# Four moves in the order of GpSimd's and ScalarE's work in a two-block fp32 transformer kernel: a weight sum, a group of DRAM copies, two roundings

## The chip, the cores and the metric

The kernel runs on one core of a Trainium2 chip. The metric is the device time of one execution in microseconds: median of 3 runs of the kernel before 1394.61 us (1393.09 to 1395.91).

## The reference, cut to what matters

A first block of two layers (a retention layer, then multi-head latent attention), each with a residual and a layer norm, is followed by a second block (neighbourhood attention, pooling, an MLP). All is fp32, 512 tokens of width 1024. The change lies in the second layer of the first block:

```
q = (rms_norm(q_lat) @ w_uq)            # 16 heads: 128 plain + 64 rotated columns
k_nope, v = split(lat @ w_up)           # lat: shared latent of width 512
p = softmax(causal(q_nope @ k_nope.T + rope(q_rope) @ k_rope.T) * scale)
o = p @ v                               # one head
y = (concat(o) * silu(gate)) @ w_out    # gate = x @ part of w_in, w_out: 2048 x 1024
x = layer_norm(ALPHA * x + y)
```

## The kernel before

**Three products for one.** An fp32 product is made of three matmuls on rounded operands: every operand is split into a rounded part (`whi`, `xhi`, ..., made on ScalarE) and the remainder (`wlo`, `xlo`, ..., the difference, made on GpSimd or VectorE). A weight panel passes from DRAM into one of two buffers `stage`, is rounded, gets its remainder, and is then read by TensorE. `split_hi` and `split_lo` do this half by half; the semaphore `w_lo` counts finished remainders, and SyncE (SP), which issues nearly all panel loads, waits for it before it overwrites a buffer.

**Pairs.** The attention runs over 8 pairs of heads, pair 0 to pair 7. A pair has four panels: M0+4i (queries), M0+4i+1 (keys and values), M0+4i+2 and M0+4i+3 (the gate, whose block product is built from seven smaller ones; `gate_sums` and `fourth_sum` add panel slots for it). TensorE's order in a pair: queries, keys, values, scores of head 0, gate products from the third panel, transposes, scores of head 1, a gate product from the fourth panel (`gate_block(x_b21, p + 3, ...)`), values of head 0, transposes, two more gate products, values of head 1. ScalarE and VectorE write their pairs out in the order in which they execute, and an instruction whose semaphore is not there holds up all behind it.

**Sums of weight panels in DRAM.** The output projection of the retention layer (AO), that of the attention layer (BO) and the MLP's last product (DN) are seven-product schemes too. Three of the seven need sums of weight panels. Such a sum is made in DRAM: ScalarE's queue copies a panel into `tsum` (`copy_blocks`, semaphore `t_copy`), and GpSimd's queue adds another to it with an accumulating DMA (`sum_step`, `up_sum`, semaphore `t_sum`). GpSimd issues these between the remainders of the pairs. A sum made of sums waits until those have landed: `sum_step(DN, 11)` waits for 35 landed sums, and so for `sum_step(DN, 10)`, issued right before it.

**The output projection BO** has 14 steps d = 0..13 of two per product. Its panels go through the same buffers and a third. SP loads d = 0 and 1 plainly; d = 2 and 3 are sums, and `seven_load` lets SP wait for 36 landed sums before d = 2 (`BO.ready` is 36), that is for all up to `sum_step(DN, 11)`. SP's order there is: loads d = 0, d = 1, three blocks of head outputs into `bT`, wait for the last pair's gate products, loads d = 2 and d = 3, store of pair 7's outputs, wait for its landing, the fourth `bT` block, `xres`, loads d = 4 and on. Each of these waits holds up all that follow it.

Names of the trace: `wlo` at L861 is GpSimd's `split_lo`, at L895 GpSimd's `weights_lo(BO, 0)`; L869 the sums; `whi` at L1714 ScalarE's `split_hi`; L1717 any other copy or rounding; L1763 `copy_blocks`; L709 SP's `seven_load`, L708 its wait for sums, L767 the `bT` loads, L729 the stores; L651 to L653 the three matmuls of a product; `grow` at L3005 the last step of VectorE's rotation.

Of the kernel before, what the change touches and what calls it, by code (L numbers as in the profile page):

```python
# [33 lines left out]
USED = 4 * HA  # L34
# [21 lines left out]
PAN = 2048  # L56
# [22 lines left out]
BO = Seven(2, 14, 14, END + 8, 8, (36, 36, 36, 36), ((2, 3), (4, 5), (6, 7), (0, 1), (2, 3), (4, 5), (6, 7)))  # L79
# [58 lines left out]
def program(nc, t, out):  # L138
    with ExitStack() as ctx:
# [258 lines left out]
        m_ws, m_k, m_u = a_s, a_qkhi, a_dec  # L398
# [436 lines left out]
        def _(pool):  # L835
# [35 lines left out]
            def sum_step(st, i, copies, base):  # L871

                k, g = divmod(i, st.dq)
                if k == 0:
                    add_to_sum(st, 0, g, block_panel(st, 2, g), copies[0], 0)
                elif k == 1:
                    add_to_sum(st, 2, g, block_panel(st, 3, g), copies[0], 0)
                elif k == 2:
                    add_to_sum(st, 1, g, sum_panel(st, 0, g), copies[1], base + i)
                else:  # L880
                    add_to_sum(st, 3, g, sum_panel(st, 1, g), copies[1], base + i)
# [7 lines left out]
            def weights_lo(st, d):  # L889

                hi, lo = seven_parts(st, d)
                for b in range(2):
                    r = slice(b * PAN // 2, (b + 1) * PAN // 2)
                    pool.wait_ge(d_thi, 2 * (st.at + d) + b + 1)
                    pool.tensor_tensor(lo[:, r], seven_stage(st, d)[:, r], hi[:, r].bitcast(F32), ALU.subtract  # L895
                                       ).then_inc(d_tlo, 1)
# [45 lines left out]
            for k in range(4 * PAIRS):  # L942
                split_lo(M0 + k, PANEL if k % 4 == 0 else PAN)
                m = 3 * (k // 4) + k % 4
                if k % 4 == 2:
                    fourth_sum(k // 4)
                if k == 2:
                    pool.wait_ge(t_h, USED + 4)
                    pool.tensor_tensor(x_t4[1], xsum[:, 3], x_t4[0].bitcast(F32), ALU.subtract).then_inc(t_l, 1)
                if k % 4 == 3:  # L950
                    continue
                if m < 3:
                    up_sum(1, m)
                elif m == 3:
                    up_sum(1, 3)
                if 5 <= m < 13:
                    sum_step(BO, m - 5, (28, 28), 16)
                elif m >= 13:
                    sum_step(DN, m - 13, (36, 44), 24)
                if m == 23:  # L960
                    sum_step(DN, 11, (36, 44), 24)
                if k == 0:
                    gate_sums()
            weights_lo(BO, 0)
            pool.wait_ge(w_lo, 2 * (L0 + 2))
            for p in range(L0 + 2, L0 + 6):
                split_lo(p)
# [738 lines left out]
        def _(act):  # L1706
# [9 lines left out]
            def copy(dst, src, signal, scale=1.0):  # L1716
                act.activation(dst, src, ACT.Copy, scale=scale).then_inc(signal, 1)  # L1717
# [41 lines left out]
            def copy_blocks(st, *which):  # L1759

                for i in which:
                    for g in range(st.dq):
                        act.dma_start(sum_panel(st, i, g), block_panel(st, (0, 3, 2, 1)[i], g)).then_inc(t_copy, 16)  # L1763
# [281 lines left out]
            def pairs(it, last=False):  # L2045
                for s in range(2):
                    n = 8 * it
                    p = M0 + 4 * s

                    def c(per, k):  # L2050
                        return 2 * per * it + (per * s + k)


                    split_hi(p + 1, m_g, c(4, 4), PAN, n)
                    act.wait_ge(m_q, c(3, 2))
                    copy(qn_hi[:, 0, :], bank[4][:, :], m_qhi)
                    if (it, s) == (0, 0):
                        act.wait_ge(t_s, USED + 4)
                        copy(x_t4[0], xsum[:, 3], t_h)
                    act.wait_ge(m_qr32, c(1, 1))  # L2060
                    for e in range(2):
                        f = slice(ROPE * e, ROPE * e + ROPE)
                        copy(qr[f, e, :], rtmp[f, 0, :], m_qhi)
                    act.wait_ge(m_q, c(3, 3))
                    copy(qn_hi[:, 1, :], bank[5][:, :], m_qhi)
                    def gate_hi():
                        act.wait_ge(m_ws, c(4, USED + 3))
                        split_hi(p + 2, m_q, c(3, 3), PAN, n)

                    if (it, s) == (0, 0):  # L2070
                        gate_hi()
                    for m in range(2):
                        act.wait_ge(m_kv, c(4, m + 1))
                        copy(kn_hi[:, m, :], bank[m][:, :], m_kvhi)
                    for m in range(2):
                        if m == 1 and (it, s) != (0, 0):
                            gate_hi()
                        act.wait_ge(m_kv, c(4, m + 3))
                        copy(vb_hi[:, 2 * m:2 * m + 2, :].rearrange("p t n -> p (t n)"), bank[2 + m][:, :], m_kvhi)

                    def exps(e):
                        for i, q in enumerate(Q_ORDER):
                            w = (q + 1) * P
                            at = q * (q + 1) // 2 * P
                            act.wait_ge(m_nb, c(8, 4 * e + i + 1))
                            act.activation(prob[:, at:at + w], bank[4 + q][:, 0:w], ACT.Exp, scale=-1.0,  # L2086
                                           bias=sm[:, 1, 4 * e + q:4 * e + q + 1],
                                           accum_out=sm[:, 2, 4 * e + q:4 * e + q + 1]).then_inc(m_exp, 1)

                    def turned(e, b):  # L2090
                        w = (512, 384, 384)[b]
                        act.wait_ge(m_t, c(6, 3 * e + b + 1))
                        copy(pt_hi[:, (0, 512, 896)[b]:(0, 512, 896)[b] + w], bank[1 + e + b][:, 0:w], m_pthi)

                    def tanh(m, r, src):
                        act.wait_ge(m_st[m], 32 * it + (16 * s + 16))
                        act.activation(gt[:, m, r], src, ACT.Tanh, scale=0.5).then_inc(m_th, 1)

                    def next_hi(b):
                        act.wait_ge(m_g, c(4, 6))  # L2100
                        if last and s == 1:
                            if b == 0:
                                weights_hi(BO, 0)
                        else:
                            split_hi(p + 4, None, 0, PANEL, n, (b,))

                    exps(0)
                    act.wait_ge(m_g, c(4, 5))
                    act.wait_ge(m_gt, c(3, 3))
                    copy(gate_kept[:, 0:SEQ], bank[1][:, :], m_k)  # L2110
                    act.wait_ge(m_ws, c(4, USED + 4))
                    split_hi(p + 3, m_kv, c(4, 4), PAN, n)
                    if (it, s) == (0, 0):
                        act.wait_ge(t_l, USED + 4)
                    for b in range(3):
                        turned(0, b)
                    exps(1)
                    next_hi(0)
                    for b in range(3):
                        turned(1, b)  # L2120
                    act.wait_ge(m_u, c(5, USED + 4))
                    tanh(0, first_t, bank[0][:, first_t])
                    tanh(0, second_t, gate_kept[:, 0:HALF])
                    next_hi(1)
                    if last and s == 1:

                        act.wait_ge(bld[0], 32)
                        operand_hi(BO, 0)
                    act.wait_ge(m_u, c(5, USED + 5))
                    tanh(1, slice(0, SEQ), gate_kept[:, HALF:])  # L2130
                    for d in range(16):
                        if (1, 2, 4, 5)[d // 4] == 2 * it + s:
                            if d % 8 == 0:
                                act.wait_ge(t_copy, 16 * (29 + d))
                            act.dma_start(sum_panel(DN, (0, 2, 1, 3)[d // 4], d % 4),
                                          block_panel(DN, (0, 2, 3, 1)[d // 4], d % 4)).then_inc(t_copy, 16)

            act.wait_ge(t_copy, 16 * 21)
            copy_blocks(BO, 0, 1, 2, 3)
            for it in range(PAIRS // 2):  # L2140
                pairs(it, it == PAIRS // 2 - 1)
            act.wait_ge(bld[1], 32)
# [1366 lines left out]
```

## Time and profile before

| | us |
|---|---|
| median of 3 runs | 1394.61 |
| profiled execution | 1388.88 |
| its span | 1387.0 |
| TensorE matmul busy | 1355.6 |
| VectorE busy | 1081.8 |
| ScalarE busy | 767.8 |
| GpSimd busy | 355.4 |

The profiled execution is 5.73 us below the median; its span leaves out 1.9 us of it. TensorE is busy nearly throughout, so what other engines do costs time only where TensorE's idle time can be traced to it, or where a chain of loads and remainders keeps up with TensorE so closely that it decides when the next product may start.

### The profile page before, as it was taken

How to read it: one execution, taken by the hardware profiler on the slowest of the kernel's cores; microseconds unless marked ns; L12 is line 12 of the kernel's file. 1: busy time of each engine (PE TensorE's matmuls, PEld its weight loads, DVE VectorE, ACT ScalarE, POOL GpSimd, SP SyncE). 2: the span in 40 equal slices, each digit the busy share in tenths (PEclk: the TensorE clock that was granted, in tenths of full speed). 3: DMA queues.
4: the chain of work that ended last, by engine and by line, in shares of the span. 5: the costliest groups of instructions: out<-in, count | busy, mean ns of one | idle time of the engine just before them, and what ended most of it. 6: DMA issues, size and time to landing. Idle time of an engine off the chain costs nothing.

```text
span 1387.0 us, 19933 instructions
## 1 busy us (share of the span) xinstructions
PE 1355.6 (98%) x7596; PEld 1180.2 (85%) x7596; DVE 1081.8 (78%) x1751; ACT 767.8 (55%) x1233; POOL 355.4 (26%) x189
## 2 busy tenths in 40 slices
PE   9999999999999999999999979999999999999998
PEld 7788888888788888998899868777888999998887
DVE  7979697889967866766676668946786898889895
ACT  5453635466545544554455346657865665666554
POOL 2050514110135544645364320024304000000000
PEclk9999999999999999999999989999999999999999
DMA  6458575476378938785877688354122576456552
GB/s 267 175 167 240 193 211 166 149 270 212 123 230 215 309 93 261 236 252 147 264 217 238 168 286 313 126 203 136 63 95 76 160 194 180 145 183 212 190 191 104
DMA packets 55485, 265.65 MB, mean 192 GB/s; under 512 B 5744, under 2 KB 10480, under 8 KB 30576
## 3 DMA queue, kind: packets, MB, share of 16 engines
q1 hardware_dynamic: 38592, 166.71, 33.8%
q0 software_dynamic: 5760, 41.95, 15.5%
q10 hardware_dynamic: 11056, 55.97, 11.0%
q8 instruction: 47, 0.77, 0.2%
q14 instruction: 30, 0.25, 0.1%
HBM read 255.70 MB, written 92.80 MB: 251 GB/s over the span
## 4 chain that ended last, share of the span: by engine, by line
PE 69%; DVE 17%; DMA 6%; ACT 3%; issue 2%; POOL 2%; SPq 0%; DVEq 0%; ACTq 0%; POOLq 0%
PE bank L651 20%; PE bank L653 20%; PE bank L652 20%; PE bank L1494 3%; DVE wlo L2414 3%; DMA stage<-in_w 2%; POOL wlo L861 2%; PE bank L1381 2%; DVE wlo_a L2414 1%; DMA v_spill<-v_tok 1%; DMA tsum<-tsum 1%; DVE xlo L2414 1%; DMA bT<-o_spill 1%; DVE xres L2476 1%; PE bank L1409 1%
## 5 line engine op out<-in xcount | busy, mean ns | idle before, releaser
L861 POOL TENSOR_TENSOR wlo<-stage,whi 128x1024 fp32r<-128x1024 f32 (+2 forms) x84 | 202.9, 2449 | 397.7 <-ACT whi L1714 311.3
L1717 ACT ACTIVATE whi<-stage 128x1024 fp32r<-128x1024 f32 (+2 forms) x155 | 148.2, 1002 | 108.9 <-PE bank L653 91.6
L2414 DVE TENSOR_TENSOR wlo<-stage,whi 128x1024 fp32r<-128x1024 f32 (+1 forms) x133 | 152.9, 1179 | 11.7 <-ACT whi L1717 11.7
L651 PE MATMUL bank<-xhi,whi 128*128 128x256 f32 (+1 forms) x428 | 134.7, 315 | 10.5 <-POOL wlo L861 7.7
L652 PE MATMUL bank<-xlo,whi 128*128 128x256 f32 (+1 forms) x428 | 133.6, 312 | 0.0
L653 PE MATMUL bank<-xhi,wlo 128*128 128x256 f32 (+1 forms) x428 | 133.6, 312 | 0.0
L1714 ACT ACTIVATE whi<-stage 128x1024 fp32r<-128x1024 f32 (+2 forms) x90 | 89.4, 1035 | 22.7 <-issue 16.2
L651 PEld LDWEIGHTS bank<-xhi,whi 128*128 128x128 f32 x428 | 80.9, 189 | 16.4 <-POOL wlo L861 7.9
L652 PEld LDWEIGHTS bank<-xlo,whi 128*128 128x128 f32 x428 | 81.0, 189 | 5.0
L653 PEld LDWEIGHTS bank<-xhi,wlo 128*128 128x128 f32 x428 | 81.0, 189 | 5.0
L651 PE MATMUL bank<-whi,xhi 128*128 128x512 f32 (+1 forms) x204 | 78.4, 384 | 1.0 <-POOL wlo L861 0.6
L653 PE MATMUL bank<-whi,xlo 128*128 128x512 f32 (+1 forms) x204 | 77.3, 379 | 0.0
L652 PE MATMUL bank<-wlo,xhi 128*128 128x512 f32 (+1 forms) x204 | 77.2, 378 | 0.0
L910 POOL TENSOR_TENSOR wlo<-stage,whi 128x1024 fp32r<-128x1024 f32 x12 | 30.1, 2528 | 107.7 <-ACT whi L1717 107.7
L1717 ACT ACTIVATE whi<-oT 128x1024 fp32r<-128x1024 f32 x34 | 34.1, 1053 | 37.8 <-DVE oT L2875 17.9
L2086 ACT ACTIVATE prob<-bank,sm 128x512 f32<-128x512 f32 (+1 forms) x64 | 33.2, 524 | 29.6 <-DVE sm L3085 29.6
L651 PE MATMUL bank<-ql_hi,whi 128*128 128x512 f32 x120 | 47.1, 393 | 0.6 <-POOL wlo L861 0.6
L653 PE MATMUL bank<-ql_hi,wlo 128*128 128x512 f32 x120 | 46.7, 390 | 0.0
L652 PE MATMUL bank<-ql_lo,whi 128*128 128x512 f32 x120 | 46.7, 389 | 0.0
L651 PEld LDWEIGHTS bank<-whi,xhi 128*128 128x128 f32 x204 | 38.3, 188 | 9.1 <-POOL wlo L861 1.5
L2414 DVE TENSOR_TENSOR wlo_a<-stage,whi_a 128x1024 fp32r<-128x1024 f32 x38 | 45.7, 1219 | 0.0
L653 PEld LDWEIGHTS bank<-whi,xlo 128*128 128x128 f32 x204 | 38.3, 188 | 7.0
(533 smaller groups left out, 4396.5 us busy)
## 6 DMA issues: line engine op xcount, KB each, us to landing
stage<-in_w SPq DMA_DIRECT2D x63, 1024.0 KB, 4.9
tsum<-in_w ACTq DMA_DIRECT2D x32, 1024.0 KB, 12.0
stage<-tsum SPq DMA_DIRECT2D x32, 1024.0 KB, 4.8
tsum<-in_w POOLq DMA_DIRECT2D x16, 1024.0 KB, 10.5
tsum<-tsum POOLq DMA_DIRECT2D x16, 1024.0 KB, 9.7
stage<-in_w SPq DMA_DIRECT2D x24, 512.0 KB, 6.2
stage<-in_w SPq DMA_DIRECT2D x8, 1152.0 KB, 5.7
usum<-in_w POOLq DMA_DIRECT2D x8, 1024.0 KB, 10.8
```

Source lines behind the costliest of these rows:

```text
L651: pe.matmul(dst, a_hi, b_hi, start=start, stop=False, skip_group_check=onto)
L652: pe.matmul(dst, a_hi, b_lo, start=False, stop=False, skip_group_check=onto)
L653: return pe.matmul(dst, a_lo, b_hi, start=False, stop=stop, skip_group_check=onto)
L861: pool.tensor_tensor(lo[:, to], stage[p % 2][:, r], hi[:, to].bitcast(F32), ALU.subtract).then_inc(w_lo, 1)
L910: pool.tensor_tensor(lo[:, r], a_staged(h, j)[:, r], hi[:, r].bitcast(F32), ALU.subtract).then_inc(g_plo, 1)
L1381: last = pe.matmul(bank[4 + q][:, 0:w], left, right, start=i == 0, stop=i == 4)
L1409: last = pe.transpose(dst[min(kt, 2)][:, at:at + P], prob[:, src:src + P], ident[:, :])
L1494: last = pe.matmul(bank[m][:, :], left[:, k, m * P:(m + 1) * P], right[:, k, :], start=i == 0, stop=i == 23)
L1714: act.activation(parts(p)[0][:, to], stage[p % 2][:, r], ACT.Copy).then_inc(w_hi, 1)
L1717: act.activation(dst, src, ACT.Copy, scale=scale).then_inc(signal, 1)
L2086: act.activation(prob[:, at:at + w], bank[4 + q][:, 0:w], ACT.Exp, scale=-1.0, bias=sm[:, 1, 4 * e + q:4 * e + q + 1], accum_out=sm[:, 2, ...
L2414: dve.tensor_tensor(dst, src, hi.bitcast(F32), ALU.subtract).then_inc(signal, 1)
```

## The change

Four edits. (1) GpSimd: `sum_step(DN, 11)` goes from the third panel of pair 7 to a place behind the remainders of pair 7's fourth panel and of BO's first panel. (2) ScalarE: the eight copies for BO, ahead of pair 0, go into pair 0, behind the rounding of its third panel. (3) ScalarE, pair 0: that rounding (`gate_hi`) goes ahead of the copies of the rotated queries. (4) ScalarE, every pair: the second half of the next pair's query panel (`next_hi(1)`) is rounded ahead of the first two tanh.

```diff
@@ gpsimd
                 elif m >= 13:
                     sum_step(DN, m - 13, (36, 44), 24)
-                if m == 23:
-                    sum_step(DN, 11, (36, 44), 24)
                 if k == 0:
                     gate_sums()
             weights_lo(BO, 0)
+            sum_step(DN, 11, (36, 44), 24)
             pool.wait_ge(w_lo, 2 * (L0 + 2))
@@ scalar, pairs
                     copy(qn_hi[:, 0, :], bank[4][:, :], m_qhi)
+                    def gate_hi():
+                        act.wait_ge(m_ws, c(4, USED + 3))
+                        split_hi(p + 2, m_q, c(3, 3), PAN, n)
+
                     if (it, s) == (0, 0):
                         act.wait_ge(t_s, USED + 4)
                         copy(x_t4[0], xsum[:, 3], t_h)
+                        gate_hi()
+                        act.wait_ge(t_copy, 16 * 21)
+                        copy_blocks(BO, 0, 1, 2, 3)
                     act.wait_ge(m_qr32, c(1, 1))
                     for e in range(2):
                         f = slice(ROPE * e, ROPE * e + ROPE)
                         copy(qr[f, e, :], rtmp[f, 0, :], m_qhi)
                     act.wait_ge(m_q, c(3, 3))
                     copy(qn_hi[:, 1, :], bank[5][:, :], m_qhi)
-                    def gate_hi():
-                        act.wait_ge(m_ws, c(4, USED + 3))
-                        split_hi(p + 2, m_q, c(3, 3), PAN, n)
-
-                    if (it, s) == (0, 0):
-                        gate_hi()
                     for m in range(2):
@@
                     for b in range(3):
                         turned(1, b)
+                    next_hi(1)
                     act.wait_ge(m_u, c(5, USED + 4))
                     tanh(0, first_t, bank[0][:, first_t])
                     tanh(0, second_t, gate_kept[:, 0:HALF])
-                    next_hi(1)
@@
-            act.wait_ge(t_copy, 16 * 21)
-            copy_blocks(BO, 0, 1, 2, 3)
             for it in range(PAIRS // 2):
```

GpSimd's program at the end of pair 7, both kernels in one: `wlo` at L861 with 1024 columns twice are the remainders of the third panel, those with 1024 and 512 of the fourth, L895 that of BO's first panel, `tsum` the sums.

```order
 L861 TENSOR_TENSOR wlo<-stage,whi 128x1024 x2
 L853 TENSOR_TENSOR stage<-stage 128x512
-L869 DMA tsum<-tsum 128x2048 x2
+L869 DMA tsum<-tsum 128x2048
 L861 TENSOR_TENSOR wlo<-stage,whi 128x1024
 L861 TENSOR_TENSOR wlo<-stage,whi 128x512
 L895 TENSOR_TENSOR wlo<-stage,whi 128x1024 x2
+L869 DMA tsum<-tsum 128x2048
 L861 TENSOR_TENSOR wlo<-stage,whi 128x1024 x8
```

The second of the two sums now follows four remainders that stood behind it.

ScalarE's program at the start of pair 0, before: `ql_hi` is the last work ahead of the pair, `whi` 128x1024 the rounding of a panel (first the second panel, later the third), `qr` the rotated queries.

```order
205 L1717 ACTIVATE ql_hi<-bank,cols 128x512 x6
206 L1763 DMA tsum<-in_w 128x2048 x8
207 L1714 ACTIVATE whi<-stage 128x1024 x2
208 L1717 ACTIVATE qn_hi<-bank 128x512
209 L1717 ACTIVATE xhi<-xsum 128x4x256
210 L1717 ACTIVATE qr<-grow 64x512 x2
```

The same place after:

```order
205 L1716 ACTIVATE ql_hi<-bank,cols 128x512 x6
206 L1713 ACTIVATE whi<-stage 128x1024 x2
207 L1716 ACTIVATE qn_hi<-bank 128x512
208 L1716 ACTIVATE xhi<-xsum 128x4x256
209 L1713 ACTIVATE whi<-stage 128x1024 x2
210 L1762 DMA tsum<-in_w 128x2048 x8
```

The eight copies stand three groups of instructions later, with the third panel's rounding ahead of them and the rotated queries behind them.

## Rows read from the trace of the kernel before

**Rows 1.** The page, busy time of TensorE in the whole span
```profile
PE 1355.6 (98%) x7596; PEld 1180.2 (85%) x7596; DVE 1081.8 (78%) x1751; ACT 767.8 (55%) x1233; POOL 355.4 (26%) x189
```
**Rows 2.** Waits of TensorE, 428 to 850 us: total, times, longest us
```profile
PE bank L651 <- POOL wlo L861: 8.3, 2, 7.7
...
PE bank L1381 <- DVE kn L2414: 1.0, 1, 1.0
```
**Rows 3.** The chain that ended last, whole span: start, us, what
```profile
789.87 11.21 DMA tsum<-tsum
...
819.96 8.36 DMA o_spill<-gt
...
838.76 1.23 DVE wlo L2414
```
**Rows 4.** Timeline of GpSimd, pairs 6 and 7: start, us, what, idle before
```profile
746.86 3.83 POOL L861 TENSOR_TENSOR wlo<-stage,whi 128x1024 fp32r<-128x1024 f32 x2 [0.28 <-ACT whi L1714]
...
801.64 0.84 POOL L869 DMA_DIRECT2D tsum<-tsum  x1 [10.95 <-DMA tsum<-tsum]
...
805.72 4.99 POOL L895 TENSOR_TENSOR wlo<-stage,whi 128x1024 fp32r<-128x1024 f32 x2
```
**Rows 5.** Timeline of ScalarE, end of pair 7 and start of BO
```profile
790.97 1.57 ACT L1714 ACTIVATE whi<-stage 128x1024 fp32r<-128x1024 f32 x2
...
798.92 2.00 ACT L1717 ACTIVATE whi<-stage 128x1024 fp32r<-128x1024 f32 x2
...
824.61 2.01 ACT L1717 ACTIVATE whi_a<-stage 128x1024 fp32r<-128x1024 f32 x2 [1.19 <-DMA stage<-tsum]
```
**Rows 6.** Timeline of TensorE, end of pair 7 and BO's steps 0 and 4
```profile
804.89 0.58 PE L651 MATMUL bank<-xhi,whi 128*128 128x256 f32 x1 [7.66 <-POOL wlo L861]
...
818.59 0.50 PE L651 MATMUL bank<-whi,br_hi 128*128 128x512 f32 x1 [1.84 <-DVE br_lo L2414]
...
840.48 0.39 PE L651 MATMUL bank<-whi,br_hi 128*128 128x512 f32 x1
```
**Rows 7.** Busy time of a stretch: engines, TensorE's granted clock, DMA share, GB/s
```profile
804.00:808.00 4.00, 3.11 (x13) 3.06 (x14) 0.00 (x0) 0.00 (x0) 4.00 (x3) 0.50 0.99 199
```
**Rows 8.** Timeline of SP's queue, 802 to 816 us
```profile
806.54 1.57 SPq L767 DMA_DIRECT2D bT<-o_spill  x3
814.93 0.81 SPq L709 DMA_DIRECT2D stage<-tsum  x2
```
**Rows 9.** Waits of SP's queue, 800 to 830 us
```profile
SPq L709 <- PE bank L653: 5.4, 1, 5.4
...
SPq L708 <- DMA tsum<-tsum: 1.4, 1, 1.4
```
**Rows 10.** The page, panel loads from `tsum` by SP, median us to landing
```profile
stage<-tsum SPq DMA_DIRECT2D x32, 1024.0 KB, 4.8
```
**Rows 11.** The sum issued at 801.64 us alone: time to landing
```profile
DMA to landing us min/median/max: 7.9/7.9/7.9
```
**Rows 12.** The sum issued at 717.81 us alone, beside four copies: time to landing
```profile
DMA to landing us min/median/max: 16.2/16.2/16.2
```
**Rows 13.** Timeline of ScalarE and its queue, pair 0
```profile
444.94 2.74 ACTq L1763 DMA_DIRECT2D tsum<-in_w  x4
447.78 2.01 ACT L1714 ACTIVATE whi<-stage 128x1024 fp32r<-128x1024 f32 x2 [3.13 <-issue]
...
461.55 1.29 ACT L1717 ACTIVATE qr<-grow 64x512 fp32r<-64x512 f32 x2 [9.33 <-DVE grow L3005]
```
**Rows 14.** Timeline of VectorE, pair 0
```profile
449.34 2.54 DVE L3005 TENSOR_TENSOR grow<-grow 128x512 f32<-128x512 f32 x1
...
460.82 0.69 DVE L3005 TENSOR_TENSOR grow<-grow 128x512 f32<-128x512 f32 x1
```
**Rows 15.** Timeline of GpSimd, pair 0
```profile
448.92 5.25 POOL L861 TENSOR_TENSOR wlo<-stage,whi 128x1024 fp32r<-128x1024 f32 x2 [7.05 <-ACT whi L1714]
...
470.78 2.63 POOL L949 TENSOR_TENSOR xlo<-xsum,xhi 128x1024 fp32r<-128x1024 f32 x1
```

## The prediction

> **What bounds the kernel now.** I read the page's busy times first: TensorE is busy for 1355.6 of 1387.0 us [rows 1], so the change can win little but what TensorE waits for. The list of TensorE's waits between 428 and 850 us, where all four edits lie, has next: 8.3 us for GpSimd's remainders in two waits, one of 7.7 us (the other is then 0.6 us), and 1.0 us for VectorE's remainder of the keys [rows 2]. The long one ends at 804.89 us [rows 6]. Third, the chain that ended last shows what stands behind it: a sum of panels of 11.21 us, then remainders, later a store of head outputs (8.36 us), panel loads, and VectorE's remainder of that panel at 838.76 us, from where it runs on through VectorE [rows 3]. TensorE begins the step that needs this remainder at 840.48 us without a wait [rows 6], only 0.5 us after its first half is there (838.76 + 1.23). So two things bound this place: GpSimd's wait for the sum, and, 35 us later and hidden behind it, SP's chain of loads. Last I read the timelines of the engines in both places.
>
> **Edit 1, the sum.** Before, GpSimd issues the eleventh and the twelfth DN sum back to back; the second waits for the first to land, 10.95 us [rows 4], and the fourth panel's remainder, rounded on ScalarE from 790.97 us [rows 5], stands behind it. After, that remainder starts as in pair 6, 0.28 us behind its wait for ScalarE [rows 4]: the first half of a rounding of 1.57 us is done at about 792.0, the remainder runs 3.83 us, to 795.9. TensorE needs it from about 797 (804.89 less 7.66). The 7.66 us go. With them goes a stretch at half clock: the granted clock is 0.50 (1.2 GHz) from 804 to 808 us [rows 7], after that idle time; its cost is half of that busy time or more, 2 to 3.5 us. TensorE alone would then be some 10 us earlier at the end of pair 7.
>
> Most of that is given back. SP may load BO's step 2 only when all 36 sums have landed, and the moved sum is the thirty-sixth. Before, it was issued at 801.64 us and landed 7.9 us later [rows 11], at 809.5; SP then waited 5.4 us more for TensorE, and issued the load at 814.93 [rows 8, 9]. After, the sum stands behind BO's first remainder: that panel's rounding starts at 798.92 [rows 5], the remainder 1.1 us later and takes 4.99 us [rows 4], so it ends at 805.0; I take 805.3, since VectorE now works beside GpSimd there. How long the sum takes then is not shown by before, since SP's queue was nearly empty while it moved. Its bounds are 7.9 us [rows 11] and the 16.2 us of a sum beside four copies of ScalarE's queue [rows 12]. I take 11.2 us, that of the sum before it, which moved beside SP loads [rows 3]: after, SP issues BO's second panel and the three `bT` loads, 4 MB, from 796 on, when the fourth panel's remainder is done, instead of from 806 [rows 8], so the moved sum has them beside it. It lands at 805.3 + 11.2 = 816.5. SP's wait for sums grows from 1.4 us to about 12.
>
> The Trainium skill, "DMA: Bandwidth & Descriptors", section "Issuing engines are not separate DMA queues", says that transfers from all issuing engines run on the same 16 DMA engines and interleave. By it the sum cannot keep its 7.9 us beside 4 MB of SP's loads; the two durations of neighbouring sums, 11.2 and 7.9 us, agree. Without it the edit would be worth 6.5 us instead of 3.2 (first rival).
>
> From there SP's chain: the load of step 2 is issued at 816.6. Before, it landed just ahead of ScalarE's rounding at 824.61 [rows 5], 9.7 us after its issue, behind the `bT` loads; after, those are nearly through, and the median of 4.8 us holds [rows 10]: 821.4, or 3.2 us earlier. All that follows hangs on it in order (load of step 3, store of pair 7, wait for it, fourth `bT` block, `xres`, load of step 4) with nothing else beside it, before as after; so VectorE's remainder comes at 835.6, and TensorE's step 4 at about 837. TensorE has slack up to there: steps 0 to 3 take 840.48 − 818.59 = 21.9 us, so they could begin as late as 815 without costing anything, while the `bT` block they wait for is asked for 10 us earlier. It will wait for it some 3 us, and some 2 us each at steps 2 and 4. **Edit 1: −3.2 us**; −6.5 (7.9 us landing) to +1.8 (16.2 us).
>
> **Edits 2 and 3, pair 0.** The eight copies cost ScalarE 3.13 us of idle time ahead of the second panel's rounding at 447.78 [rows 13]; TensorE did not wait for that panel, so this alone wins nothing. After, they stand where ScalarE waits 9.33 us for the rotated queries [rows 13]. Into that gap, from 452.2 to 461.55, go the third panel's rounding, as long as the second's (2.01 us), and eight issues at 2.74/4 = 0.69 us, together 7.5 us. They fit by 1.8 us, less what the rounding waits for the queries' last product; the queue runs ahead of the engine, so the issues begin while the rounding runs, and I expect `qr` where it was. No cost. If the issues ran longer, each 0.69 us would delay keys and scores by as much. The rounding no longer stands between `qr` and the copies of the keys, and the 1.0 us wait for the keys' remainder [rows 2] could go.
>
> But GpSimd's work moves too. VectorE's last addition of a rotation, both operands in SBUF, takes 0.69 us with GpSimd idle and 2.54 us beside a GpSimd remainder [rows 14, 15]. After, the third panel's remainder, the gate sum and the 2.63 us remainder at 470.78 [rows 15] follow the queries' products instead of `qr`, several us earlier, so that they lie beside VectorE's second rotation and its remainders of the rotated queries, which have the same form. One of these is then held for most of a 2.63 us instruction, which eats what the rounding's move gave. I take −0.2 us; bounds −1.0 (the wait goes) and +0.6 (held for one more instruction than gained, 2.63 less the 2.01 us rounding).
>
> The Trainium skill, "SBUF — State Buffer", section "Who interferes with whom", states that a VectorE instruction with two SBUF inputs and a GpSimd instruction that reads SBUF exclude each other for a whole instruction. By it the remainders of the rotated queries are held, and the gain is 0.2 us; were only the additions of rows 14 held, it would be 1.0. Before does not show these remainders beside GpSimd.
>
> The copies' later start moves their load on the DMA engines back by some 13 us (from the rounding of 447.78 to that of the third panel); the first that need them are BO's sums in pair 1, and the panels loaded beside them are used only after pair 0.
>
> **Edit 4, the next queries' half.** In pair 0 the other 0.6 us of [rows 2] is the second half of the next queries' remainder; with the pipeline refilled, 0.8 us. Rounded ahead of two tanh, and with its panel loaded earlier (the gate sum that frees the buffer comes sooner), it is in time: −0.8 us, 0 if GpSimd is late for another reason. In pairs 1 to 6 TensorE waits for no such half (both waits of [rows 2] are placed), and the tanh behind it waited for VectorE anyway: 0.
>
> **Sum**: −3.2 − 0.2 − 0.8 = −4.2 us on the profiled execution's 1388.88, 1384.7 us. The runs' median stands 5.73 us higher, so I predict 1390.4 us.
>
> **Rivals.** (A) The sum lands in 7.9 us as before: SP's chain is 6.5 us early, the total −7.5, 1387.1 us. For it: [rows 11]; against: 4 MB beside it. (B) It lands after 12.5 to 14 us: the chain gains 1.9 to 0.4 us, the total is −2.9 to −1.4, about 1392.5 us: no change that can be told. For it: 4 MB is a heavier load than the earlier sum had beside it. (C) Slower: the sum takes the 16.2 us of [rows 12] and lands at 821.5. Step 2's panel lands at 826.4, its remainder is ready 2.4 us later, and TensorE, through with step 1 at about 821, waits 7.7 us, as long as the wait after which the clock fell. Some 10 us at half clock then cost it 5 us: step 4 at 828.8 + 10.9 + 5 = 844.7 instead of 840.48, +4.2 − 1.0 = +3.2, 1397.8 us. It decides from a landing time of about 15 us on. Against it: no copies of ScalarE's queue are under way at that time.
>
> **How the numbers follow.** My forecast has 0.57, A 0.13, B 0.20, C 0.10. A difference of 0.2% (2.8 us) is what can be told from none. Faster: forecast and A, 0.70; same: B, 0.20; slower: C, 0.10. The range takes in A and B and leaves C out: 1386.5 to 1394.0; the forecast's own is 1388.5 to 1391.8.
>
> **What would show it.** Right: the 7.66 us wait and the half clock are gone; SP's wait for sums at BO's step 2 is about 12 us; TensorE waits at BO's steps 0, 2 and 4; `qr` in pair 0 starts at 461 to 462. Wrong: SP's load of step 2 is issued before 814 or after 819 (in before's time, with pair 0's gain added), the eight issues run into `qr`, or TensorE waits for another panel in pair 0 or 1.

## The result, and the profile after

The changed kernel takes 1381.97 us (median of 9 runs), the kernel before 1392.59 us (9 runs): ratio 0.9935, 95% interval 0.9918 to 0.9951. In a second comparison it was 0.9945 (0.9930 to 0.9960). The forecast was 1390.4 us, range 1386.5 to 1394.0: the direction was right, the gain about twice the forecast in the second comparison (−7.6 us by the medians for −4.2) and 2.5 times in the first (−10.6 us).

TensorE's work is the same; it is the waiting that changed [rows 1]:

```profile
PE 1354.7 (98%) x7596; PEld 1180.1 (86%) x7596; DVE 1087.2 (79%) x1751; ACT 769.2 (56%) x1233; POOL 356.2 (26%) x189
```

TensorE's waits from 428 to 850 us, total, times, longest, after. None of those of [rows 2] is left; new ones stand in BO, which begins at 803 us.

```profile
PE bank L651 <- DVE wlo L2412: 4.8, 2, 3.4
PE bank L651 <- DVE br_lo L2412: 3.8, 1, 3.8
PE bank L1326 <- ACT q_tok L1716: 0.4, 1, 0.4
```

**The moved sum.** GpSimd's timeline after, end of pair 7: the two sums stand 15.5 us apart, and the fourth panel's remainder (789.03) no longer waits behind a landing, as it did in [rows 4].

```profile
786.80 0.82 POOL L869 DMA_DIRECT2D tsum<-tsum  x1
789.03 3.82 POOL L861 TENSOR_TENSOR wlo<-stage,whi 128x1024 fp32r<-128x1024 f32 x2 [1.41 <-ACT whi L1713]
797.61 4.78 POOL L895 TENSOR_TENSOR wlo<-stage,whi 128x1024 fp32r<-128x1024 f32 x2 [4.76 <-ACT whi L1716]
802.31 0.82 POOL L869 DMA_DIRECT2D tsum<-tsum  x1
```

The second sum lands 10.9 us after its issue [rows 11: 7.9], and SP waits for it in place of TensorE [rows 9]. The first row is the sum's time to landing, the second SP's longest wait, the third its loads of steps 2 and 3 [rows 8: 814.93].

```profile
DMA to landing us min/median/max: 10.9/10.9/10.9
```
```profile
SPq L708 <- DMA tsum<-tsum: 16.3, 1, 16.3
```
```profile
813.32 0.81 SPq L709 DMA_DIRECT2D stage<-tsum  x2
```

So TensorE comes to BO 13.4 us early and waits there at steps 0, 1 and 4, and its granted clock falls to 0.50 and 0.52 (1.2 GHz) twice, each time after such a wait. TensorE's rows at the three steps [rows 6], then the two stretches (busy times by engine, granted clock, DMA share, GB/s):

```profile
807.16 0.80 PE L651 MATMUL bank<-whi,br_hi 128*128 128x512 f32 x1 [3.81 <-DVE br_lo L2412]
815.80 0.47 PE L651 MATMUL bank<-whi,br_hi 128*128 128x512 f32 x1 [1.36 <-DVE wlo L2412]
835.80 0.76 PE L651 MATMUL bank<-whi,br_hi 128*128 128x512 f32 x1 [3.43 <-DVE wlo L2412]
```
```profile
807.00:810.00 3.00, 2.84 (x7) 2.29 (x8) 1.39 (x3) 0.00 (x0) 0.00 (x0) 0.50 0.98 221
834.00:841.00 7.00, 5.20 (x12) 4.12 (x13) 6.53 (x6) 5.26 (x7) 0.00 (x0) 0.52 0.62 231
```

**Pair 0.** ScalarE's timeline after: the third panel's rounding waits 2.61 us for TensorE, the eight issues (1.20 + 4.42 us) follow it and end at 460.59, and the rotated queries (`qr`) start at 460.64.

```profile
454.89 1.06 ACT L1713 ACTIVATE whi<-stage 128x1024 fp32r<-128x1024 f32 x1 [2.61 <-PE bank L653]
454.94 1.20 ACTq L1762 DMA_DIRECT2D tsum<-in_w  x2
...
456.17 4.42 ACTq L1762 DMA_DIRECT2D tsum<-in_w  x6
460.64 1.29 ACT L1716 ACTIVATE qr<-grow 64x512 fp32r<-64x512 f32 x2 [3.73 <-issue]
```

VectorE's timeline at that time, the first line before, the other three after: the shared rotated keys are rounded (`CAST`) in 0.43 us where that took 2.54 beside GpSimd's remainder of the second panel, and the queries' rotation ends at 457.90 + 1.08 = 458.98, 2.5 us earlier than in [rows 14].

```profile
451.91 2.54 DVE L3030 CAST kr<-grow 128x512 fp32r<-128x512 f32 x1
```
```profile
449.38 1.69 DVE L3003 TENSOR_TENSOR grow<-grow 128x512 f32<-128x512 f32 x1
451.11 0.43 DVE L3028 CAST kr<-grow 128x512 fp32r<-128x512 f32 x1
...
457.90 1.08 DVE L3003 TENSOR_TENSOR grow<-grow 128x512 f32<-128x512 f32 x1
```

**Where the 7 us of the two profiled executions went.** Measured between five points of TensorE's program, the same in both kernels (in before's time: an instruction's start at 440.7 us, pair 1's first at 491.67, the end of the one ahead of the 7.66 us wait, the one that waits for VectorE's normalized rows at 893.98, the end of the last): pair 0 50.96 to 48.86, pairs 1 to 7 305.56 to 304.54, BO with the waits ahead of it 96.75 to 95.97, the rest 487.64 to 484.48 us. Together −7.1 us. Of this −3.2 lies where the change touches nothing.

### The profile page after: what moved, and what is told of

It reads as the page before. It is cut to its first block, busy times and chain, and to the rows that moved or that the text cites. A ratio compares the mean times of both kernels' runs of the same rounds, so it can differ in the third digit from the quotient of the medians.

```text
span 1380.0 us, 19932 instructions
## 1 busy us (share of the span) xinstructions
PE 1354.7 (98%) x7596; PEld 1180.1 (86%) x7596; DVE 1087.2 (79%) x1751; ACT 769.2 (56%) x1233; POOL 356.2 (26%) x189
## 3 DMA queue, kind: packets, MB, share of 16 engines
q10 hardware_dynamic: 11056, 55.97, 10.9%
## 4 chain that ended last, share of the span: by engine, by line
PE 76%; DVE 15%; DMA 4%; ACT 2%; issue 2%; POOL 1%; SPq 0%; ACTq 0%; DVEq 0%; POOLq 0%
PE bank L651 22%; PE bank L653 22%; PE bank L652 22%; PE bank L1493 3%; DVE wlo L2412 3%; PE bank L1380 2%; DVE wlo_a L2412 1%; PE bank L1408 1%; DMA v_spill<-v_tok 1%; POOL wlo L861 1%; DMA tsum<-tsum 1%; DVE xlo L2412 1%; DVE xres L2474 1%; DMA stage<-tsum 1%; DVE ar_lo L2412 1%
## 5 line engine op out<-in xcount | busy, mean ns | idle before, releaser
L861 POOL TENSOR_TENSOR wlo<-stage,whi 128x1024 fp32r<-128x1024 f32 (+2 forms) x84 | 202.1, 2426 | 434.8 <-ACT whi L1713 348.4
```

The lines of the kernel that those rows point to most:

```text
L861: pool.tensor_tensor(lo[:, to], stage[p % 2][:, r], hi[:, to].bitcast(F32), ALU.subtract).then_inc(w_lo, 1)
```

## The experiments

Each was timed beside runs of the kernel before. The table holds the timed ratio to before with its interval, and the four stretches of each kernel's profiled execution, from their traces.

| kernel | ratio | pair 0 | pairs 1-7 | BO | rest |
|---|---|---|---|---|---|
| before | | 50.96 | 305.56 | 96.75 | 487.6 |
| e8 before again | | 54.13 | 305.62 | 96.61 | 485.0 |
| e1 edit 1 | 0.9990 (0.9975-1.0005) | 53.18 | 309.25 | 95.06 | 488.6 |
| e2 edits 2+3 | 0.9972 (0.9961-0.9983) | 48.78 | 308.19 | 96.95 | 486.6 |
| e3 edit 4 | 0.9977 (0.9963-0.9991) | 50.92 | 304.74 | 96.93 | 486.9 |
| e5 edit 4, pairs 1-7 | 0.9993 (0.9983-1.0004) | 52.99 | 304.70 | 96.68 | 485.6 |
| e10 added wait | 0.9998 (0.9984-1.0011) | 51.28 | 306.04 | 96.30 | 486.0 |
| e6 edits 2 to 4 | 0.9966 (0.9954-0.9979) | 48.86 | 304.58 | 97.25 | 485.6 |
| after | 0.9935 (0.9918-0.9951) | 48.86 | 304.54 | 95.97 | 484.5 |
| e9 after again | 0.9945 (0.9930-0.9960) | 48.73 | 304.56 | 94.32 | 485.9 |
| e4 after, 32 sums | 0.9936 (0.9919-0.9952) | 48.81 | 304.56 | 92.60 | 484.5 |
| e7 and sum late | 0.9913 (0.9898-0.9929) | 48.87 | 304.58 | 89.28 | 487.8 |
| e11 and block first | 0.9889 (0.9871-0.9906) | 48.83 | 304.56 | 88.35 | 486.0 |

Read down the columns. Pair 0 varies from 50.9 to 54.1 us in every kernel without edits 2 and 3, and is 48.73 to 48.87 in all seven with them. Pairs 1 to 7 vary from 305.6 to 309.3 without edit 4, and are 304.54 to 304.74 in all eight with it. The rest varies from 484.5 to 488.6 with no relation to the edits.

**e1 to e3, each edit by itself.** e1 is the GpSimd part of the diff, e2 the ScalarE part without `next_hi(1)`, e3 `next_hi(1)` alone.

> Before with the moved sum alone. Theory (the parts add up; the 2.9 us that TensorE has won by pair 7 in the changed kernel comes from the other edits): no shift up to pair 7, the 7.66 us wait and the half clock gone, the moved sum lands about 11 us after its issue, most given back; TensorE 1.5 to 2 us earlier at BO's step 4, about 4 us at the end: 0.997 of the time before. Rival (the moved sum is nearly the whole gain, and what pairs 0 to 7 win is lost again at BO): 0.994 to 0.995. Second rival (the loads' chain in BO eats all of it): 0.999 to 1.000.

> Before with the copies behind the roundings and the gate panel ahead of the rotated queries, no moved sum, the next queries' half as before. Theory: TensorE is 1.1 us earlier at pair 0's scores (the 1.0 us wait for the keys' remainder gone, since GpSimd's remainder comes behind those of the rotated queries), and the second wait, 0.65 us, stays: -1.1 us by pair 1 and about that at the end, 0.9990 to 0.9993. Rival (these edits also give the slow gain over pairs 1 to 7, by earlier loads): -2 to -2.5 us at pair 7. Rival (the 1.1 us is a run's chance): no shift.

> Before with the next queries' half ahead of two tanh alone. Theory: only the 0.65 us wait at pair 1's queries goes, -0.65 us, 0.9995, and nothing in pairs 1 to 6. Rival (it also wins a little in every pair, 0.1 to 0.15 us): -0.65 at pair 1, -1.5 us by pair 7, 0.999. Rival (the half waits for a load that comes late without the other edits): 0 us.

The ratios add up (−1.0, −2.8 and −2.3 thousandths, −6.1 together, against −5.5 and −6.5 for the whole). Most of the gain comes from the edits that the prediction priced at −1.0 us, so all three expectations have the shares wrong: e2 and e3 won more than any line of theirs allowed, and e1 timed as its second rival had it (0.999), though its BO stretch keeps 1.7 us of the gain. Edits 2 and 3 were not timed apart from each other. The profiled executions of e1 and e2 were the slowest of the timed runs of their kernels (1393.84 and 1388.35 us, medians 1390.42 and 1386.00), so their rows of the table show stalls that the median run need not have. e1's also shows a stall that the first one of before has not. Pair 3, VectorE's addition of gates, both operands in SBUF, then GpSimd at that time:

```profile
614.58 3.33 DVE L3107 TENSOR_TENSOR xres<-xres 128x256 f32<-128x256 f32 x1
```
```profile
613.12 0.84 POOL L869 DMA_DIRECT2D tsum<-tsum  x1 [2.26 <-DMA tsum<-tsum]
613.69 3.93 POOL L861 TENSOR_TENSOR wlo<-stage,whi 128x1024 fp32r<-128x1024 f32 x2
```

GpSimd waited 2.26 us for an earlier sum, so its next remainder started late, 0.89 us ahead of the addition, and the addition stood until both halves of the remainder were through. The same addition in the changed kernel, whose GpSimd is on time, falls between the halves:

```profile
610.18 1.11 DVE L3106 TENSOR_TENSOR xres<-xres 128x256 f32<-128x256 f32 x1
```
```profile
606.40 0.83 POOL L869 DMA_DIRECT2D tsum<-tsum  x1
608.63 3.83 POOL L861 TENSOR_TENSOR wlo<-stage,whi 128x1024 fp32r<-128x1024 f32 x2 [1.39 <-ACT whi L1713]
```

In e2, without edit 4, three of these additions take 2.54, 1.31 and 2.02 us: ahead of the first GpSimd waits 1.49 us for an earlier sum, as in e1, and ahead of the other two its fourth sums wait for panels (first row, 480 to 785 us). Not every held addition stands behind a late remainder: the one of 2.54 us started 1.56 us behind it, as additions of 1.12 us do in before. With edit 4, in the changed kernel, only the 0.2 us behind its own instruction and a sum are left (second row).

```profile
POOL stage L853 <- DMA stage<-in_w: 3.5, 2, 2.1
```
```profile
POOL stage L853 <- POOL wlo L861: 0.8, 5, 0.2
POOL stage L853 <- DMA tsum<-tsum: 0.2, 1, 0.2
```

**e5, edit 4 in pairs 1 to 7 only; e8, before once more.**

```diff
+                    if (it, s) != (0, 0):
+                        next_hi(1)
                     act.wait_ge(m_u, c(5, USED + 4))
                     tanh(0, first_t, bank[0][:, first_t])
                     tanh(0, second_t, gate_kept[:, 0:HALF])
-                    next_hi(1)
+                    if (it, s) == (0, 0):
+                        next_hi(1)
```

> Before with the next queries' half ahead of two tanh in pairs 1 to 7 only; pair 0 as before. Theory (what this edit wins lies in the later pairs: their panel is asked for earlier, GpSimd no longer waits for its landing at the fourth sum, so its next remainder never starts late and VectorE's addition of gates is never held for 2 to 3.3 us): 0.9975 to 0.9985, most of what the edit gave in all pairs (0.9977); GpSimd waits 0 us for a panel's landing at its fourth sums of pairs 1 to 6, and each of the additions takes 1.1 us. Rival (the edit's worth is the 0.65 us wait of pair 0, as the prediction had it): 1.0000, with the 0.65 us wait and the 1.3 us gain gone together.

> The kernel before, once more, for another profiled execution. Theory (its first profiled execution, 1388.88 us, was a lucky one: its runs reach from 1387 to 1396 us since VectorE's additions of gates, or its scaling of probabilities in pair 0, are held by a remainder of GpSimd in some executions): an execution above 1390 us shows at least one of these instructions at 2 us or more, with a wait of TensorE's transposes or products behind it. Rival (the spread comes from the clock or from transfers elsewhere): the additions at 1.05 to 1.12 us as in the first, and the difference lies behind pair 7.

e5's trace is as its theory has it (GpSimd waits for no panel at a fourth sum, every addition at 1.05 to 1.12 us, pairs 1 to 7 at 304.70), but its timed gain, 0.7 thousandths, is too small to tell from none: the theory's 1.5 to 2.5 missed. Against the two profiled executions of before, whose additions all take 1.12 us or less, e5 gains 0.9 us in pairs 1 to 7, which is about these 0.7 thousandths; the holds that the theory counted on are in e1's and e2's executions. In pair 0 e5's and e8's executions show one more stall. e8, pair 0: VectorE's last scaling of probabilities, GpSimd's remainder, and TensorE's transposes. In the first execution of before the scaling started at 474.18 us, ahead of the remainder at 474.47, and took 0.36.

```profile
474.33 3.74 DVE L3095 TENSOR_SCALAR prob<-prob,sm 128x256 f32<-128x256 f32 x1
```
```profile
474.12 3.79 POOL L861 TENSOR_TENSOR wlo<-stage,whi 128x1024 fp32r<-128x1024 f32 x2
```
```profile
478.12 0.44 PE L1409 MATMUL bank<-ident,prob 128*128 128x128 f32 x2 [2.61 <-DVE prob L3095]
```

Who starts first, by 0.2 us, decides here over 3.4 us of VectorE and 2.6 us of TensorE, and TensorE's granted clock is 0.51 (1.2 GHz) behind that wait, from 479 to 482 us. Of the five profiled executions with the old order, three have the hold (3.74 us in e8 and e1, 2.54 in e5, the remainder 0.04 to 0.21 us ahead) and two have not (0.36 us in the first of before and in e3, the scaling 0.27 to 0.29 us ahead). The Trainium skill, "SBUF — State Buffer", section "Who interferes with whom", says that `tensor_scalar`, the form of this scaling, can take the port pair that VectorE shares with GpSimd, and that the order of issue decides who is blocked. The trace agrees: 0.36 us when it starts ahead of the remainder, 3.74 when it starts behind. The prediction used that section only for instructions with two SBUF inputs. e8 has the hold at 1389.04 us already, below the 1390 of its expectation, because its rest was 2.7 us shorter than the first execution's.

**e10, before with the scaling protected.**

```diff
             for k in range(4 * PAIRS):
+                if k == 3:
+                    pool.wait_ge(m_p, 4)
                 split_lo(M0 + k, PANEL if k % 4 == 0 else PAN)
```

> Before, with one wait added: in pair 0 GpSimd starts the remainder of the gate's second panel only when VectorE has scaled the four blocks of probabilities of the first head. Theory (in most executions of before this remainder starts first and holds the last scaling for 2.5 to 3.7 us, which TensorE's transposes wait for; the first profiled execution is one in which VectorE came first): 1 to 2.5 us less than before, 0.998 to 0.999, the last scaling at 0.36 us, no wait at the transposes of pair 0. Rival (the hold costs nothing at the end, since the sum's landing in pair 7 sets the time whatever happens ahead of it): 1.000.

The scaling takes 0.35 us here, and still the time is that of before (0.9998): the theory's 0.998 to 0.999 was missed, though the interval, down to 0.9984, doesn't exclude 1 to 2 us. The profiled execution shows another stall of pair 0: ScalarE waits for the next pair's query panel, and TensorE for its remainder, 1.5 us:

```profile
484.06 1.17 ACT L1716 ACTIVATE whi<-stage 128x1152 fp32r<-128x1152 f32 x1 [2.34 <-DMA stage<-in_w]
```
```profile
PE bank L651 <- POOL wlo L861: 1.5, 1, 1.5
```

That panel is asked for when GpSimd's last gate sum of pair 0 has freed its buffer: at 470.85 us in before, where ScalarE waited 1.42 us for it, and at 463.17 us after, where it waits none. So pair 0 held three stalls in the old order (VectorE's remainder of the keys, the scaling behind GpSimd, the late panel); taking one away by a wait leaves the others, while edits 2 and 3, by doing GpSimd's gate work 8 us earlier, take away all three. What each of the three is worth in the median isn't shown; together, by e2, they are 2.8 thousandths, 3.9 us.

**e6, the changed kernel with the sum back where it was, and e9, the changed kernel again.**

> The changed kernel with the sum where it was. Theory (the moved sum is worth what the traces show from pair 7 to BO's step 4 and little more: -2.9 us already there before it, -4.7 at step 4): 1.5 to 2.5 us slower than the changed kernel, 0.9945 to 0.9955 of before. Rival (the later gains, up to -7.0 at the end, hang on the moved sum): 4 us slower, 0.9965. Rival (the moved sum gives nothing, as it gave nothing measurable by itself): 0.9935 to 0.994.

> The changed kernel once more, for a ratio on one chip and another profiled execution. Theory (edits 2 to 4 are worth about 4 to 5 us, the moved sum 2 to 4 more on top of them): 0.9935 to 0.9955 of before; every addition of gates at 1.05 to 1.12 us, no scaling of probabilities over 1.2 us, TensorE without a wait of a transpose in pairs 0 to 7. Rival (the first comparison was a good draw): 0.996 to 0.997.

e6 stands at 0.9966: the moved sum is worth 2.1 (e9) to 3.1 thousandths on top of the others, 3 to 4 us, where its theory had 1.5 to 2.5 and its first rival 4; its own stretch in the traces shows 1.3 to 2.9 us. Each ratio has an interval of 1.3 to 1.7 thousandths to either side, which covers this. e2 and e3 together are −5.1 thousandths, but e6, which has the edits of both, is −3.4. One reading fits all four ratios: edit 4 is worth 0.6 to 0.7 thousandths in pairs 1 to 7 (e5; e6 against e2) and, by itself, 1.6 more in pair 0 (e3 against e5), which edits 2 and 3 win too. Each of these differences is about as large as its noise or smaller, so this isn't shown. e9 came out as its theory had it, in the ratio and in the rows.

**e4, e7 and e11, what holds BO.** e4 changes `BO.ready` from 36 to 32; e7 issues the sum, in addition, behind the remainders of `WO + 2` to `UP`; e11, in addition, loads the first `bT` block ahead of step 1's panel.

```diff
-BO = Seven(2, 14, 14, END + 8, 8, (36, 36, 36, 36), ...
+BO = Seven(2, 14, 14, END + 8, 8, (32, 32, 32, 32), ...
```

> The changed kernel, with BO's step 2 asked for once 32 sums have landed (all that BO's panels are summed from) in place of 36. Theory (SP's wait for the moved sum gives the gain back): the load of step 2 is issued at about 803 us in place of 813.3, step 2's panel lands 3 to 5 us earlier, TensorE's 3.4 us wait at step 4 is shorter by that and the half clock behind it goes: 4 to 6 us less than the changed kernel, 0.989 to 0.991 of before. Rival (the DMA engines are full there with three blocks of heads, the sum and panels, so the order matters little): step 2's panel lands at 817 to 818 as now, step 4 at most 1 us earlier, 0.993 as the changed kernel.

> The changed kernel, with BO's step 2 asked for once 32 sums have landed and the moved sum issued some 200 us later still, behind the remainders of the last panels, out of BO's loads. Theory (the 16 DMA engines are full from 793 to 820 us, and the sum is part of that load): the second and third blocks of heads and step 2's panel land 3 to 5 us earlier than now (818.1), the waits at steps 1 and 4 (1.4 and 3.4 us) and the half clock behind the second go; 4 to 6 us less than the changed kernel, 0.989 to 0.991. Rival (the sum costs nothing there, since blocks of heads are slow for their short rows): as the kernel with 32 alone, 0.993 to 0.994, the panel at 817.

> The kernel with the sum issued late and BO's step 2 asked for after 32 sums, and SP asks for the first block of heads ahead of BO's second panel. Theory (TensorE's 4.1 us at BO's step 0 is the landing of that block, 804.5 us, behind a panel of 1 MB): it lands about 3 us earlier, the wait is 1 us or less, the half clock behind it goes; 3 to 5 us less than without, 0.988 to 0.989 of before. Rival (the second panel, now landing 3 to 4 us later, becomes the wait at step 1): the gain is given back there, 0.991 to 0.992.

e4's rival was right about the panel: SP asks for step 2 at 801.42 us, 12 us earlier, and it takes 15.8 us to land, at 817.2, where it was 818.1. What does win a little is the store behind it, landed 1.9 us earlier, and step 4 starts 3 us earlier without a second drop of the clock; timed, no difference from the changed kernel can be told. e7 takes the sum's traffic out of that place. Both ask for the same loads in the same order; the first row is 803 to 813 us in e4, the second the same 10 us in e7 (the last three columns are granted clock, DMA share and GB/s):

```profile
803.00:813.00 10.00, 6.37 (x23) 5.01 (x22) 5.70 (x8) 4.67 (x6) 0.02 (x1) 0.83 1.03 303
```
```profile
803.00:813.00 10.00, 5.93 (x19) 4.71 (x18) 6.36 (x9) 4.95 (x6) 0.00 (x0) 0.66 1.03 397
```

The DMA engines are full in both. By queue (packets, MB, share of the 16 engines' time) the same 10 us are, in e4 and then in e7:

```profile
q1 hardware_dynamic: 995, 1.97, 52.6%
q0 software_dynamic: 144, 1.05, 50.4%
```
```profile
q1 hardware_dynamic: 1461, 3.96, 102.9%
```

q0 is GpSimd's queue, q1 SP's. The sum takes half of the engines' time for its 1 MB, and SP's transfers move 1.97 MB beside it where they move 3.96 without. (The total column of the rows above, 303 and 397 GB/s, counts the sum's bytes too, so it shows only half of this.) Step 2's panel now takes 12.4 us (first row), step 0's wait is the only one left in BO (second row), and BO's stretch is 3.3 us shorter than in e4 and 5 to 6.7 us shorter than in after and e9:

```profile
DMA to landing us min/median/max: 12.4/12.4/12.4
```
```profile
PE bank L651 <- DVE br_lo L2412: 4.1, 1, 4.1
```

e7 is at 0.9913, just outside what its theory gave, and 2.2 to 3.2 thousandths below the changed kernel, at the edge of what these intervals can tell. e11 then cuts step 0's wait to 1.6 us, the clock stays at 2.4 GHz through BO, and its ratio is 0.9889 (median 1375.94 us): the fastest kernel of these, 0.5 to 0.6% below the changed one by the ratios. A part of the gain went into the wait at step 1, as its rival said:

```profile
PE bank L651 <- DVE wlo L2412: 1.8, 1, 1.8
PE bank L651 <- DVE br_lo L2412: 1.6, 1, 1.6
```

## Why the prediction was wrong

The step that failed is the price of edits 2 and 3, −0.2 us (bounds −1.0 to +0.6): they won 3.9 us. There are two ways to split the gain.

By the means of the profiled executions: pair 0 takes 52.4 us in the five kernels with the old order (e10's added wait aside) and 48.8 in the seven with the new, −3.6; pairs 1 to 7 take 306.9 us without edit 4 (five) and 304.6 with it (eight), −2.3; BO 96.8 us without edit 1 (seven) and 95.1 with it (e1, after, e9), −1.7. The sum is −7.6 us; the two timed ratios say −7.7 and −9.0. Each mean has one or two executions of a kernel, and that of pairs 1 to 7 leans on the slow ones of e1 and e2.

By the timed ratios, one edit on top of the other: edits 2 and 3 −3.9 us (e2; interval −2.4 to −5.4), edit 4 on top of them −0.8 (e6), the moved sum on top of all −2.9 to −4.3 (e9 and after), the last two with 2 to 3 us of noise to either side. The two ways differ on edits 1 and 4 and agree on edits 2 and 3: theirs is the only term that both put clear of its forecast.

- **Edit 1, −3.2 forecast, −1.7 here (−0.8 in the first pair of executions).** The sizes were right up to the panel of step 2: the sum's landing was 10.9 us for 11.2, SP's load was issued within 0.1 us of it, the panel took 4.8 (SP's wait was 16.3 us for 12, since it began earlier). TensorE's wait at step 2 came at step 1 instead. Then two errors show in the traces. The lead at step 4 was 4.7 us (835.80 for 840.48), but 3.1 of it TensorE had brought from pairs 0 to 7; the moved sum's own was 1.6, not 3.2 (2.8 in e9), so the chain of loads behind step 2's panel did not pass the gain on whole (step 4's panel landed at 833.31 us for 837.65). And the half clock behind the wait at step 4, which the prediction counted only in rival C, cost some 2.5 us more (the lead of 4.7 us at 835.80 is 2.1 us at 841; 1.7 us in e9). Part of it came back where TensorE, before, waited 1.65 us for VectorE at 893.98. Rival C's condition, a landing of 15 us, did not occur. The point that gave the gain back was named rightly, but e4 shows that the wait for the thirty-sixth sum is only its form: the full DMA engines are its substance.
- **Edits 2 and 3, −0.2 forecast; with pair 0's part of edit 4, −1.0; −3.6 in the mean, −2.1 in the first pair of executions, −3.9 timed without edit 4 (e2).** The prediction said that moving the copies "alone wins nothing", since TensorE did not wait for the second panel, and that GpSimd's remainders eat what the rounding's move gives. But VectorE stood behind that panel's remainder: with the copies gone ScalarE starts the panel's rounding at 444.55 us for 447.78 [rows 13], GpSimd's remainder moves with it, and the rotations are through 2.5 us earlier. One remainder of the rotated queries was held, as forecast, for 1 us more (1.67 us), by a gate sum of 1.73 us; the remainder of 2.63 us [rows 15] came after it. Since ScalarE's keys no longer stood behind a rounding, the wait of 1.0 us went all the same. The eight issues did run into `qr`, one of the prediction's signs of being wrong: it had to wait from 458.98 to 460.64 us for the last of them, 1.66 us, because the third panel's rounding began at 454.89 us and not at 452.2. TensorE waits for nothing behind it in pair 0, so no cost shows. By the traces the larger part of the gain is the scaling's hold and the late panel; the first execution of before shows no hold and 0.65 us at the next queries' remainder. The early panel load was seen; that it had been late by an amount that varies was not.
- **Edit 4, 0 in pairs 1 to 6 forecast; −1.0 in pairs 1 to 7 against the two executions of before, −2.3 in the mean; timed −3.2 us by itself in all pairs (e3), −0.8 on top of edits 2 and 3.** "TensorE waits for no such half" was read from the list of TensorE's waits. The weight load's own list has it (`PEld`, before, 495 to 790 us): three waits of 0.2 to 0.3 us for that half; a pair takes some 0.15 us more of TensorE than with edit 4. The rest is not in the executions of before at all: with the half late, GpSimd's gate sums and weight sums have no slack, and in the executions of e1, e2 and e10 some of its remainders hold VectorE's additions. In the eight with edit 4 none does. How often that happens in the timed runs isn't shown.

```profile
PEld bank L1043 <- POOL wlo L861: 0.7, 3, 0.3
```

- **The base.** The sum against the profiled execution, −4.2, is near what those two executions differ by up to the end of BO (−3.9), but by luck: −2.1, −1.0 and −0.8 us for pair 0, the other pairs and BO, where −1.0, 0 and −3.2 were forecast. The last line then took the 5.73 us by which the profiled execution lay below the median as a constant. It was the median of three runs; over nine it is 1392.59 us, 3.7 above the profiled execution, and 1389.66 to 1391.29 beside the experiments. The changed kernel's profiled execution lies 0.1 us below its median, e9's 2.1 us. It may be that the 3.7 us were in part the stalls that edits 2 to 4 remove, since this execution was 1.5 us under the mean in pair 0 and 1.4 us in the other pairs; but e8, with the stall of 3.74 us, took 1389.04 us, and e10, without it, timed as before. That isn't shown.

Open: the rest, 484.5 to 488.6 us, varies in both kernels. Two of its waits differ between executions, TensorE's on VectorE's `nz` near 950 us (1.8, 0.5 and 1.2 in before, e8 and after) and on `eight` at 1114 (1.1, 0 and 0). Why wasn't tried.

## What to carry to other kernels

One profiled execution shows one outcome: look for pairs of instructions on VectorE and GpSimd that start within some tenths of a microsecond of each other. In pair 0 the same pair cost 0.36 us in two executions and 2.54 to 3.74 in three, so an edit that moves such a pair apart can be worth more than the row shows. An engine that TensorE does not wait for can still hold another: ask who runs beside each instruction that moves. An early load, or an early free buffer, that nothing waits for in the trace can be what keeps such a pair apart. Where a gain is given back to a wait for a transfer, look at what each queue moves at a full DMA share before looking for the semaphore: moving the wait won nothing that could be timed, moving the traffic as well shortened that stretch by another 3.3 us in the traces.

## What was not expected of the hardware

A VectorE instruction that is held is not always let in between two GpSimd instructions that follow each other: 3.33 and 3.74 us are both halves of a remainder, 1.05 to 1.12 us only the end of one. And an accumulating sum of 1 MB from DRAM to DRAM took half of the time of the 16 DMA engines for 10 us (50.4%): SP's transfers moved 1.97 MB beside it and 3.96 MB without, at a share of 1.03 both times. The Trainium skill, "DMA: Bandwidth & Descriptors", section "Issuing engines are not separate DMA queues", says that transfers from all issuers interleave on these engines; the trace agrees, and adds the price. The packets of SP's transfers were smaller on average in the first case (1.97 MB in 995 against 3.96 MB in 1461), so a part of it may be that.
